# A feature projection of fp32 block products: seven in place of eight, with its sums on VectorE and GpSimd

## What was changed

The projected tiles are taken in 11 pairs. For a pair, both the contraction (1024) and the tokens (1024) are cut into halves and the two tiles form the third direction, so the result is a 2x2 arrangement of blocks, computed by seven products of four 128x128x512 matmuls each instead of eight (Strassen's scheme in Winograd's form). The sums on the side of h (S1, S2, S4, and one block of HT overwritten) are made by GpSimd in the second half of the token phase; those on the weights' side (T1 to T4) by VectorE between its work on the token tiles, stored to DRAM by GpSimd's queue and loaded again in the feature phase; `PAIRS` says which pairs are done in which tile. The seven products are put together by VectorE (`first_sums`, five additions, and `last_sums`, two) from PSUM into SBUF; ScalarE copies only the first product. Banks are handed out in turn. VectorE's taps are spread over the pairs by a fixed list, and ScalarE applies the first tap of the 31-tap and of the 4-tap convolutions. Because the sums take the place of q, k and v in SBUF, these are stored to DRAM tile by tile in the token phase and loaded in the SSD phase. The last tile's phase end is two additions and two half-tile products. The loops of the token phase on SyncE, GpSimd and VectorE are unrolled.

```diff
+    e.S1, e.S2, e.S4 = (A(AT_QT + KH * 512 * n, KH, 512) for n in range(3))
+    QK = [A(AT_V + 2 * GW * p, 2, GT, P) for p in (0, 1)]
...
+    WT, wb = quarters(at_w, 4), (quarters(at_w + 2 * D, 2), quarters(AT_V + 4 * GW, 2))
+    WB = [wb[q // 2][:, q % 2] for q in range(4)]
+    PAIRS = [(0,), (1, 2), (3,), (4, 5), (6,), (7, 8), (9, 10), ()]
...
+            for t in range(NT):
+                p = t % 2
+                if t + 2 < NT:
+                    sp.wait_ge(S.h_ready, done(t))
+                    sp.dma_start(X[p], e.d.x[(t + 2) * P:(t + 3) * P, :]).then_inc(x_ld[p], 16)
+                if t == 1:
+                    sp.wait_ge(S.tab_init, 4)
+                    sp.dma_start(e.d.tab.rearrange("(p r) c -> p (r c)", p=P), TB.bitcast(I32)).then_inc(S.tab_st, 16)
+                    sp.dma_start(e.d.h3[SEQ:SEQ + 1, :], ZROW[0:1, :]).then_inc(S.tab_st, 16)
+                if t == NT - 1:
+                    first_pair()
+                sp.wait_ge(S.v_ready, done(t))
+                sp.dma_start(d_v[:, t, :], VS[p]).then_inc(v_st[p], 16)
+                sp.wait_ge(S.qk_done, done(t))
+                sp.dma_start(d_qk[:, :, t * P:(t + 1) * P], QK[p].rearrange("p a c s -> p (a c) s")).then_inc(qk_st[p], 16)
...
+            def sums(t):
+                lo, hi = slice(t * P - 512, t * P - 512 + P), slice(t * P, t * P + P)
+                A11, A12, A21, A22 = HT[:, 0:KH, lo], HT[:, KH:KD, lo], HT[:, 0:KH, hi], HT[:, KH:KD, hi]
+                g.drain()
+                g.tensor_tensor(e.S1[:, :, lo], A21, A22, ALU.add)
+                g.drain()
+                g.tensor_tensor(e.S2[:, :, lo], e.S1[:, :, lo], A11, ALU.subtract)
+                g.tensor_tensor(A21, A11, A21, ALU.subtract)
+                g.drain()
+                g.tensor_tensor(e.S4[:, :, lo], A12, e.S2[:, :, lo], ALU.subtract)
+            def weights(n):
+                for h in range(2):
+                    g.dma_start(wb[h].rearrange("p q k n -> p (q k n)"), e.d.w_feat[n][:, D * h:D * h + D]).then_inc(S.wb_ld, 16)
+            def weights_out(n):
+                g.dma_start(e.d.w_sums[n], WT.rearrange("p q k n -> p (q k n)")).then_inc(S.sums_st, 16)
+            weights(0)
+            for t in range(NT):
+                g.wait_ge(S.hT_ready, done(t))
+                g.tensor_copy(HT[:, :, t * P:(t + 1) * P], HC[t % 2]).then_inc(S.ht_copied, 1)
+                if t >= NT // 2:
+                    sums(t)
+                for n in PAIRS[t]:
+                    g.wait_ge(S.sums_made, n + 1)
+                    if n + 1 < NPAIR:
+                        weights(n + 1)
+                    weights_out(n)
...
+            def weight_sums(n):
+                T2, T1, T4, T3 = (WT[:, q] for q in range(4))
+                v.wait_ge(S.wb_ld, 32 * n + 32)
+                if n >= 1:
+                    v.wait_ge(S.sums_st, 16 * n)
+                v.tensor_tensor(T1, WB[1], WB[0], ALU.subtract)
+                v.tensor_tensor(T3, WB[3], WB[1], ALU.subtract)
+                v.drain()
+                v.tensor_tensor(T2, WB[3], T1, ALU.subtract)
+                v.drain()
+                v.tensor_tensor(T4, WB[2], T2, ALU.subtract).then_inc(S.sums_made, 1)
...
+                for n in PAIRS[t][0:1]:
+                    weight_sums(n)
...
+                for n in PAIRS[t][1:]:
+                    weight_sums(n)
...
+    DEST = [(AS, EG)] * GT + [(pad(XR[0]), pad(XR[1]))] * 3 \
+        + [(pad(XR[0]), AS), (XR[1][:, 0:SEQ], XR[0][:, 0:SEQ]), (XR[1][:, 0:SEQ], AS), (XR[0][:, 0:SEQ], XR[1][:, 0:SEQ]), (AS, XR[0][:, 0:SEQ])]
+    SCC = [AS, XR[0][:, 0:SEQ], XR[0][:, 0:SEQ]]
+    SCH = [XR[1][:, 0:SEQ]] * 3
+    SCT = [AC[1], AC[0], AC[1]]
+    SB = [AS, AS, XR[0][:, 0:SEQ]]
+    P1, P6, P7, P5, P2, P4, P3 = range(7)
+    BANK, used = [], {}
+    for i in range(7 * NPAIR):
+        bank = min(range(8 if i < 7 * (NPAIR - 3) else 6), key=lambda b: used.get(b, -1))
+        BANK.append((bank, used.get(bank)))
+        used[bank] = i
...
+            def product(m, n, w, x):
+                bank, last = BANK[7 * m + n]
+                if last is not None:
+                    sem = S.f_evac if last % 7 == P1 else S.first if last % 7 <= P2 else S.last
+                    pe.wait_ge(sem, last // 7 + 1)
+                for k in range(KH):
+                    ins = pe.matmul(e.PS[:, bank, :], w[:, k, :], x[:, k, :], start=k == 0, stop=k == KH - 1)
                 ins.then_inc(S.f_psum, 1)
+            def pair(m, before_p4=None, before_p3=None):
+                w = W[m % 2]
+                pe.wait_ge(w_ld[m % 2], 48 * (m // 2) + 48)
+                product(m, P1, w[:, B11], HT[:, 0:KH, lo])
+                product(m, P6, w[:, T2], e.S2)
+                product(m, P7, w[:, T3], HT[:, 0:KH, hi])
+                product(m, P5, w[:, T1], e.S1)
+                product(m, P2, w[:, B21], HT[:, KH:KD, lo])
+                if before_p4:
+                    before_p4()
+                product(m, P4, w[:, T4], HT[:, KH:KD, hi])
+                if before_p3:
+                    before_p3()
+                pe.wait_ge(S.b22_ld, 16 * m + 16)
+                product(m, P3, B22, e.S4)
...
+            def means():
+                pe.wait_ge(S.last, NPAIR - 3)
+                pe.wait_ge(S.conv_done, 1)
+                channel_sums(U2, S.mu_psum)
+            for m in range(NPAIR - 2):
+                pair(m)
+            pair(NPAIR - 2, means)
+            pe.wait_ge(S.sq_ready, 1)
+            channel_sums(SQ, S.var_psum)
+            pair(NPAIR - 1, lambda: memory_transposed(0), lambda: memory_transposed(1))
...
+            def out(m):
+                act.wait_ge(S.f_psum, 7 * m + P1 + 1)
+                act.activation(DEST[m][0][:, 0:HALF], e.PS[:, BANK[7 * m + P1][0], :], ACT.Copy).then_inc(S.f_evac, 1)
...
+            def first_tap(c):
+                act.wait_ge(S.u_ready, c + 1)
+                act.activation(U2[:, c, :], UP[:, c, 0:SEQ], ACT.Identity, scale=col("cf_w", c * CF_K), bias=col("cf_b", c)).then_inc(S.tap0, 1)
+            def xbc_first_tap(t):
+                act.wait_ge(S.last, N_X + t // 2 + 1)
+                act.activation(AC[t % 2], XR[t % 2][:, 0:SEQ], ACT.Identity, scale=col("ssd_w", t * SSD_K), bias=col("ssd_b", t)).then_inc(S.x_tap0, 1)
...
+            def first_sums(m):
+                a1, a2, b1, b2 = blocks(m)
+                v.wait_ge(S.f_evac, m + 1)
+                v.wait_ge(S.f_psum, 7 * m + P2 + 1)
+                add(a2, a1, bank(m, P6))
+                v.drain()
+                add(b1, a2, bank(m, P5))
+                add(a1, a1, bank(m, P2))
+                v.drain()
+                add(a2, a2, bank(m, P7))
+                v.drain()
+                add(b2, a2, bank(m, P5)).then_inc(S.first, 1)
+                v.drain()
+            def last_sums(m):
+                a1, a2, b1, b2 = blocks(m)
+                v.wait_ge(S.f_psum, 7 * m + P3 + 1)
+                add(a2, a2, bank(m, P4))
+                add(b1, b1, bank(m, P3)).then_inc(S.last, 1)
+                v.drain()
 
             def gate(c):
-                v.wait_ge(S.f_evac, 2 * c + 2)
+                v.wait_ge(S.sig_ready, c + 1)
...
+            def taps(n0, n1):
+                for n in range(n0, n1):
+                    c, k = n // (CF_K - 1), n % (CF_K - 1) + 1
+                    u = UP[:, c, k:k + SEQ]
+                    if k == 1:
+                        v.wait_ge(S.tap0, c + 1)
+                    v.scalar_tensor_tensor(U2[:, c, :], u, col("cf_w", c * CF_K + k), U2[:, c, :], ALU.mult, ALU.add)
...
+            n = 0
+            for m in range(NPAIR - 2):
+                k = (0, 11, 11, 11, 6, 6, 6, 9, 8)[m]
+                taps(n, n + k); n += k
+                first_sums(m)
+                k = (0, 2, 2, 2, 2, 2, 2, 2, 2)[m]
+                taps(n, n + k); n += k
+                last_sums(m)
+                if m < GT:
+                    if 1 <= m:
+                        taps(n, n + 1); n += 1
+                    gate(m)
+                elif m <= N_S:
+                    taps(n, n + 1); n += 1
+                    xbc(2 * (m - N_X))
+                    if m < N_S:
+                        xbc(2 * (m - N_X) + 1)
+                elif m == N_S + 1:
+                    short(0)
+                    short_taps(0)
+                    v.wait_ge(S.dt_exp, 1)
+                    v.tensor_scalar(TS, TS, 1.0, None, ALU.add).then_inc(S.dt_one, 1)
+            short(1)
+            taps(n, GT * (CF_K - 1))
             v.sem_inc(S.conv_done, 1)
-            v.wait_ge(S.dt_exp, 1)
-            v.tensor_scalar(TS, TS, 1.0, None, ALU.add).then_inc(S.dt_one, 1)
-            v.wait_ge(S.rx_ready, 1)
-            for p in (0, 1):
-                v.tensor_scalar(X[p], X[p], rx[:, p:p + 1], None, ALU.mult).then_inc(S.xh_ready, 1)
+            v.tensor_tensor(YSC[:, 0, :], SB[0], SCT[0], ALU.mult).then_inc(S.a_done, 1)
+            short_taps(1)
+            first_sums(NPAIR - 2)
```

(133 more changed lines are left out.)

109 lines of the change are left out of this document (40 added, 69 removed).

## The program it belongs to

```python
SEQ, D_MODEL = 1024, 1024          # h is 1024 x 1024
proj = h @ w_in
(z, xbc, dt_raw, sc_b, sc_c, sc_h, q, k, v, cf_a, cf_g) = split_last(proj, IN_SIZES)
xbc = jax.nn.silu(causal_dwconv(xbc, ssd_conv_w, ssd_conv_b))          # 896 channels, 4 taps
...
y_sc = sc_b * causal_dwconv(sc_c * sc_h, sc_conv_w)                     # 384 channels, 3 taps
...
u = causal_dwconv(cf_a * jax.nn.sigmoid(cf_g), cf_conv_w, cf_conv_b)    # 384 channels, 31 taps
y_cf = jax.nn.silu(layer_norm(u, cf_ln_g, cf_ln_b))
```

## The kernel as it stood

| | |
|---|---|
| median of three runs | 1900.51 us (1896.92 to 1902.52) |
| the profiled execution, its own time | 1895.92 us |
| its span in the profile | 1894.2 us |
| TensorE busy | 1759.1 us (93%) |
| VectorE busy | 610.8 us (32%) |
| ScalarE busy | 290.6 us (15%) |
| GpSimd busy | 119.5 us (6%) |
| mean granted TensorE clock | 0.972 |

### Its profile

The page is one execution under the profiler, slowest core; times in us unless marked ns, Lnnn a source line. Parts: engine busy times, 40 slices in busy tenths (PEclk is TensorE's granted clock), DMA queues, the critical chain, the costliest instruction groups (busy, mean ns, idle before and its releaser), DMA issues. The chain is left out here.

```text
span 1894.2 us, 16216 instructions
## 1 busy us (share of the span) xinstructions
PE 1759.1 (93%) x6026; PEld 880.0 (46%) x6026; DVE 610.8 (32%) x978; ACT 290.6 (15%) x559; POOL 119.5 (6%) x118
## 2 busy tenths in 40 slices
PE   7999999999989888999889999973999999999995
PEld 4555444444456555444355565553444444443442
DVE  2222199962146764000144333326131000000000
ACT  2221102111011354000111211110010111110110
POOL 1000000000000000000000000001231111111110
PEclk9999999999999899999899999985999999999998
DMA  5010111111031400300300000034899999999982
GB/s 211 23 46 1 56 34 39 39 34 34 11 134 45 190 11 20 139 22 22 133 22 23 23 22 22 23 133 154 313 391 399 408 405 405 407 389 391 390 335 97
DMA packets 43339, 283.94 MB, mean 150 GB/s; under 512 B 6827, under 2 KB 7355, under 8 KB 30594
## 3 DMA queue, kind: packets, MB, share of 16 engines
q1 hardware_dynamic: 32386, 257.59, 34.2%
q0 software_dynamic: 10880, 25.37, 4.8%
HBM read 267.62 MB, written 23.70 MB: 154 GB/s over the span
## 5 line engine op out<-in xcount | busy, mean ns | idle before, releaser
L1848 PE MATMUL psum<-arena 128*128 128x512 f32 (+1 forms) x1024 | 337.3, 595 | 1.3 <-DVE arena L1904 1.3
L406 PE MATMUL psum<-arena 128*128 128x512 f32 x704 | 302.9, 592 | 1.6 <-PEq L158 1.6
L1318 PE MATMUL psum<-arena 128*128 128x512 f32 x512 | 227.3, 600 | 5.0 <-DVE arena L1405 2.8
L1848 PEld LDWEIGHTS psum<-arena 128*128 128x128 f32 (+1 forms) x1024 | 131.9, 164 | 184.0 <-issue 182.3
L406 PEld LDWEIGHTS psum<-arena 128*128 128x128 f32 x704 | 133.6, 190 | 169.2 <-issue 169.2
L260 PE MATMUL psum<-arena 128*128 128x512 f32 x384 | 168.5, 598 | 1.3 <-DVE arena L296 1.3
L1148 PE MATMUL psum<-arena 128*128 128x512 f32 x384 | 165.0, 592 | 1.6 <-DVEq L104 1.6
L1318 PEld LDWEIGHTS psum<-arena 128*128 128x128 f32 x512 | 96.5, 192 | 118.5 <-issue 112.4
L1874 PE MATMUL psum<-arena 128*128 128x512 f32 x256 | 113.1, 594 | 6.5 <-DMA arena<-w_down 6.5
L501 DVE SCALAR_TENSOR_TENSOR arena<-arena 128x1024 f32<-128x1024 f32 x90 | 115.6, 1284 | 7.3 <-issue 0.4
L1148 PEld LDWEIGHTS psum<-arena 128*128 128x128 f32 x384 | 72.9, 190 | 93.1 <-issue 93.1
(11 more groups left out here) (255 smaller groups left out, 1496.7 us busy)
## 6 DMA issues: line engine op xcount, KB each, us to landing
arena<-w_gu SPq DMA_DIRECT2D x64, 2048.0 KB, 21.3
arena<-w_down SPq DMA_DIRECT2D x32, 2048.0 KB, 21.5
arena<-w_feat SPq DMA_DIRECT2D x22, 512.0 KB, 3.3
arena<-x SPq DMA_DIRECT2D x16, 512.0 KB, 3.6
arena<-ca_wkv SPq DMA_DIRECT2D x8, 1024.0 KB, 7.2
arena<-w_out SPq DMA_DIRECT2D x1, 6144.0 KB, 18.1
arena<-ca_wq POOLq DMA_DIRECT2D x2, 2048.0 KB, 14.5
arena<-ca_wo POOLq DMA_DIRECT2D x1, 4096.0 KB, 17.2
```

The source lines that it names most:

```text
L406: ins = pe.matmul(e.PS[:, 2 * j + h, :], W[j][:, k, :], HT[:, k, 512 * h:512 * h + 512], start=k == 0, stop=k == KD - 1)
L1318: ins = pe.matmul(out[:, 512 * h:512 * h + 512], src[:, k, :], w[h][:, k, :], start=k == 0, stop=k == KD - 1)
L1848: ins = pe.matmul(out, XT[p][:, k, 0:tokens_], WGU[x % 3][k // 4][:, k % 4, c * EH:(c + 1) * EH], start=k == 0, stop=k == KD - 1)
```

## Measured

Faster: a run takes 0.95% less time than it did.

| | before | after |
|---|---|---|
| median of the runs | 1898.72 us (4 runs) | 1880.54 us (4 runs, 1879.43 to 1883.58) |
| ratio, with its 95% interval | | 0.9905 [0.9883, 0.9927] |
| span of the profiled execution | 1894.2 us | 1879.7 us |
| TensorE busy | 1759.1 us | 1729.4 us |
| VectorE busy | 610.8 us | 691.1 us |

What follows compares the result with a forecast made beforehand. The prediction took TensorE to bound the kernel where the change acts: 37.9 us saved, less 9.5 of stalls, 1.5 at the phase's end and 1.5 at the start, about 25 us, giving 1875 us, range 1865 to 1888.

Steps and rivals of the forecast that it cites:

- The saved product: Feature phase, TensorE: seven products instead of eight cut a pair from 27.5 to 24.1 us, taking 37.9 us off the path.
- VectorE's price: Feature phase: seven additions per pair at 692 ns with a drain, about 5.3 us, 58 us in all; taps take 1284 ns.
- the way to a slower kernel: Feature phase: additions twice as long would need 53 us more of VectorE than its slack holds; kernel near 1928 us; slower, chance 0.03.
- TensorE's waits for the additions: Feature phase: stalls of about 9.5 us, 1 to 3 us over pairs 4 to 6, about 6.5 us at pair 9.
- The longer end of the phase: End of the feature phase: it gets longer, costing 1.5 us.
- The start: Start of the kernel: an added 1 MB load loses an estimated 1.5 us.
- The rest of the token phase: Token phase: VectorE busy 9.5 us of 40, so weight sums (about 6 us a tile at most) and GpSimd's sums hide.

## Review

### Why the prediction was right, and which step missed

The prediction was 1875 us, faster, with 1865 to 1888; measured were 1880.54 us and a ratio of 0.9905 [0.9883, 0.9927]. The main cause of the gain is that TensorE does seven eighths of the feature products: 308 matmuls in place of 352 (616 and 704 records in the profile), 37.9 us at full clock. That they lie on the path was shown by computing one product of each pair twice, all else kept: the feature phase, from its first to the end of its last product, grew from 291.3 to 317.3 us and the kernel from 1880.5 to 1907.4 us.

The time lay in the range, but the gain was 18.2 us where the sum gave 25.4, and 14.5 us between the two profiled executions. Against the sum these lack 8.0 us in the token phase (9.5 where it had 1.5) and 4.7 us of lower clock; the other terms came out 0.9 us better, and the rest of the span was 0.9 us shorter. The range was wide enough to take both losses in.

- **The saved product, 37.9 us.** Right. With the product computed twice, 26.8 us of it returned in the kernel, 26.0 in the phase: 8.7 us fell into waits that TensorE had anyway, and some 3 us were clock that the waits had cost (the products were 4.7 us above the rate of before with the waits, 1.6 us without).
- **VectorE's price.** Right in size: 77 additions at 686 ns, foreseen at 692 ns, and taps of 1284 ns as before. VectorE paced TensorE only in three places, not over the phase, so the way to a slower kernel, additions of twice that length, did not arise.
- **TensorE's waits for the additions, foreseen as 9.5 us: 1 to 3 us over pairs 4 to 6, and 6.5 us ahead of pair 9.** Right in sum (8.7 us) and in the worst place (6.3 us); wrong for the rest, as pairs 4 to 6 had no wait, and 0.75 and 1.61 us fell in pairs 7 and 8. That the sum came so near is for this part luck. The large wait comes from the order: from pair 8 on six banks of PSUM are in turn in place of eight, so pair 9's first product needs a bank that VectorE frees behind eight taps. With five of these taps placed behind pair 8's last sums, VectorE did the same work, that wait was gone, and the kernel took 1871.4 us.
- **The longer end of the phase, 1.5 us.** Right: 3.01 us from the last product to the next phase's first transpose, 1.65 before.
- **The start, 1.5 us for an added 1 MB load.** No row gave this term. The first of the eight tiles of 128 tokens ended 1.7 us later than before, but with the load issued later 0.7 us of it stayed; what part is the load's is open.
- **The rest of the token phase, where VectorE's and GpSimd's sums would hide at no cost.** Wrong; this is the step that failed. The phase ended 9.5 us later than before, 1.7 of it at the start and 0.6 at the step into the next phase; 7.2 us come from tiles 4 to 7 (the first is tile 0). The prediction counted VectorE's idle time (9.5 us busy of 40) and did not ask where in the tile the sums would stand. In tile 4, a set of weight sums needs the store of the set before it, for which VectorE waited 9 us, until 125.3 us, and stands right ahead of the squares and the norm of q and k, for which TensorE waits at the end of the tile. At the same time GpSimd's sums of h began (126.3 us): VectorE's additions took 1.60 us in place of 0.69 and the squares 1.85 in place of 0.96. This chain of VectorE's, up to the normed q and k, ended 1.2 us too late in tile 4 and 2.1 us in tile 6, and each time the next projection took 1.0 to 1.5 us longer than its 20.77.

That GpSimd's sums were needed for the waits in tiles 4 and 6 is shown: with them moved out of these tiles and the same 9 us wait for the store, the chain ended 1.5 us ahead of TensorE, the feature phase began at 207.9 instead of 215.2 us, and the kernel took 1874.0 us. That the late store was needed there too is read from other tiles, and no run took it away: in tile 5 of the kernel after the weight sums were done 5 us before the squares could start, in tile 7 none stood ahead of them and the squares took 1.82 us beside GpSimd's sums, and in neither did TensorE wait.

Each can also stall TensorE by itself. With all sets of weight sums placed behind the norm, but two of them in each early tile, the second waited 8.8 us for its store and ran just ahead of the next tile's norm; TensorE waited 0.9 us in a tile in which GpSimd made no sums, and the kernel took 1879.8 us. With GpSimd's sums for two tiles gathered in tile 7, TensorE waited 0.4 us there with no weight sums ahead of the norm. In tile 2 of the kernel after, a set waited 8.3 us for its store with no GpSimd sum beside it, and TensorE didn't wait: how late in the tile the chain starts decides.

What GpSimd slowed and what not agrees with the Trainium skill, page "SBUF — State Buffer", section "Who interferes with whom": a VectorE instruction with two inputs in SBUF contends with a GpSimd instruction that reads SBUF, and a reduction does not. Here additions with both inputs in SBUF went from 0.69 to 1.60 us, and the reduction that ran beside the last of GpSimd's sums kept its 0.95 us.

Both losses cured together, with the first load of weights issued later, gave 1865.8 us (ratio to before 0.982 [0.9789, 0.9852]).

### What to carry to other kernels

Added work hides in an engine's idle time only if it is also ready to run there: before counting idle time, ask what releases the added work and what stands behind it in the engine's order. A wait for the store of a single buffer moves the work to where the store lands, not where the program puts it. Where two engines share PSUM banks in turn, walk the order bank by bank; five taps in another place were worth 9 us here, with no work saved. And a sum of TensorE's waits is too small where its clock falls behind them: here 8.7 us of waits in the phase and 2.1 us ahead of it came with 4.7 us of lower clock.

### What the runs showed of the hardware

- GpSimd's first addition behind the drain (an instruction that the kernel puts between operations that use one another's results) began only when the 1 MB store on its own queue had landed: its copy of h ended at 118.5 us, the addition began at 126.3, and VectorE, which waits for that store, was released at 125.3. In tiles 5 and 6 the two began at 142.4 and 142.2 us, and at 176.5 and 176.2. A drain between two of the additions, when no transfer was under way, cost 0.15 us. That the drain waits for the queue's transfers is read from these times and was not tried by itself; it would explain why GpSimd's and VectorE's sums met so exactly.
- The length of a gap in TensorE's work didn't decide whether the clock fell behind it. In the kernel after, gaps of 1.2 and 0.3 us at the end of tile 4 were followed by a granted clock of 0.66 from 135 to 140 us; a gap of 1.6 us among the products (at 417 us) was not: the 40 records behind it took 17.43 us, and in the undisturbed last pair 40 took 17.33. With all weight sums behind the norm, the gaps at the end of tile 3 were 0.91 and 0.35 us, and the clock read 1.00 from 113 to 118 us; those at the end of tile 4 were only 0.18 and 0.34 us, and it read 0.66 from 137 to 142:

```profile
112.19 0.87 PE L326 MATMUL psum<-arena 128*128 128x128 f32 x6 [0.91 <-DVE arena L378]
113.42 20.86 PE L315 MATMUL psum<-arena 128*128 128x512 f32 x48 [0.35 <-DVE arena L364]
...
137.02 0.88 PE L326 MATMUL psum<-arena 128*128 128x128 f32 x6 [0.18 <-DVE arena L378]
138.23 22.51 PE L315 MATMUL psum<-arena 128*128 128x512 f32 x48 [0.34 <-DVE arena L364]
```
